# Moving the second expert block's weight load and the last norm's vectors, and narrowing two counting scatters, in a hybrid attention / Hyena / MoE layer

## What was changed

SyncE loads the weights of expert 0 into slot 1 and then those of expert 1 into slot 0 when the out-projection is done, and its loop begins with block 2. ScalarE issues the loads of the last norm's two vectors behind the first gate activation instead of ahead of it. The two counting scatters write 16 columns a row into a small DRAM tensor of their own instead of whole rows of 1024 behind the outputs.

```diff
+        cleared_d = dram("cleared_rows", [2 * P, 16])
...
                 if t == NLAT:
                     sp.wait_ge(sem("mix_product"), NTILE)
-                    load_gate_up(1, slice(0, 1))
-                    load_down(1, slice(0, 1))
+                    for s in (1, 0):
+                        load_gate_up(s, slice(1 - s, 2 - s))
+                        load_down(s, slice(1 - s, 2 - s))
...
-            with sp.Fori(0, pairs) as i:
+
+            def load_expert(s, b):
+                e = sp.value_load(control[0:1, bass.ds(b, 1)], min_val=0, max_val=NEXP - 1)
+                sp.wait_ge(sem("up_product"), b)
+                load_gate_up(s, bass.ds(e, 1))
+                e = sp.value_load(control[0:1, bass.ds(b, 1)], min_val=0, max_val=NEXP - 1)
+                sp.wait_ge(sem("block_done"), b)
+                load_down(s, bass.ds(e, 1))
+
+            with sp.Fori(0, pairs - 1) as i:
                 for u in range(2):
-                    e = sp.value_load(control[0:1, bass.ds(2 * i + u + 1, 1)], min_val=0, max_val=NEXP - 1)
-
-                    sp.wait_ge(sem("up_product"), 2 * i + u + 1)
-                    load_gate_up(u, bass.ds(e, 1))
-                    e = sp.value_load(control[0:1, bass.ds(2 * i + u + 1, 1)], min_val=0, max_val=NEXP - 1)
-                    sp.wait_ge(sem("block_done"), 2 * i + u + 1)
-                    load_down(u, bass.ds(e, 1))
+                    load_expert(1 - u, 2 * i + u + 2)
+            load_expert(1, 2 * pairs)
...
             for u in range(2):
-                send_rows(u, clear_row[:, u:u + 1])
+                pool.indirect_dma_start(
+                    out=cleared_d[:, :], out_offset=bass.IndirectOffsetOnAxis(ap=clear_row[:, u:u + 1], axis=0),
+                    in_=ybuf[:, u, 0:16], in_offset=None,
+                    bounds_check=last_cleared, oob_is_err=False).then_inc(sem(f"y_scattered{u}"), 16)
...
+            def gate(s, count):
+                ...
+            gate(1, 1)
             act.wait_ge(sem("h2_stored0"), 16 * 5)
             act.wait_ge(sem("h2_stored1"), 16 * 4)
             act.dma_start(ln2_g, I["ln2_g"].partition_broadcast(P)).then_inc(sem("ln2_loaded"), 16)
             act.dma_start(ln2_b, I["ln2_b"].partition_broadcast(P)).then_inc(sem("ln2_loaded"), 16)
-
-            def gate(s, count):
-                ...
-            gate(1, 1)
...
-            for rows, first in ((slot_row[:, 0:1], 2 * T), (clear_row[:, 0:1], 2 * T + P), (clear_row[:, 1:2], 2 * T + 2 * P)):
+            for rows, first in ((slot_row[:, 0:1], 2 * T), (clear_row[:, 0:1], 0), (clear_row[:, 1:2], P)):
```

More of the change, by code:

```diff
@@ L729, in _ @@
             last_token, last_row = pool.to_reg(T - 1), pool.to_reg(2 * T + 4 * P - 1)
+            last_cleared = pool.to_reg(2 * P - 1)
             def gather_rows(s, b, count):
@@ L1058, in _ @@
             pairs = act.value_load(control[0:1, 60:61], min_val=1, max_val=(MAX_BLOCKS - 1) // 2)
[L1060 to L1063, removed]
             def gate(s, count):
@@ L1070, in _ @@
             gate(1, 1)
+            act.wait_ge(sem("h2_stored0"), 16 * 5)
+            act.wait_ge(sem("h2_stored1"), 16 * 4)
+            act.dma_start(ln2_g, I["ln2_g"].partition_broadcast(P)).then_inc(sem("ln2_loaded"), 16)
+            act.dma_start(ln2_b, I["ln2_b"].partition_broadcast(P)).then_inc(sem("ln2_loaded"), 16)
             with act.Fori(0, pairs) as i:
```

## The computation

```python
def hier_moe(x, grp_w, grp_b, exp_w, exp_b, w_gate, w_up, w_down):
    ...
    gl = (xt @ grp_w + grp_b).astype(jnp.float32)
    pg = jax.nn.softmax(gl, axis=-1)
    g_idx = jnp.argmax(gl, axis=-1)
    ...
    vals, idx = lax.top_k(sel, TOP_K_INNER)
    w = pg_top[:, None] * jax.nn.softmax(vals, axis=-1)
    expert_id = g_idx[:, None] * EXPERTS_PER_GROUP + idx
    ...
    for e in range(N_EXPERTS):
        h = jax.nn.silu(xt @ w_gate[e]) * (xt @ w_up[e])
        y = y + combine[:, e:e + 1] * (h @ w_down[e])

# in trunk_layer
    mix = jnp.concatenate([attn..., hyo...], axis=-1) @ p['w_out'][l]
    x = layer_norm(DEEPNORM_ALPHA * x + g1 * mix, p['ln1_g'][l], p['ln1_b'][l])
    h2 = x * (1 + sc2) + sh2
    moe = hier_moe(h2, ...)
    x = layer_norm(DEEPNORM_ALPHA * x + g2 * moe, p['ln2_g'][l], p['ln2_b'][l])
```

## Where the time went without the edit

| what | before |
|---|---|
| median of 3 runs | 1671.89 us |
| profiled execution, its own time / span | 1672.83 / 1671.0 us |
| TensorE busy | 1498.2 us (90%) |
| granted TensorE clock, mean | 0.941 |
| DMA, mean over the span | 138 GB/s |
| block 0's weights issued by SyncE | 1168.45, 1168.83, 1169.31 |
| last h2 store issued | 1177.53 |
| block 1's weights issued | 1211.87, 1212.32, 1213.97 |
| ln2 vectors issued by ScalarE | 1213.66, 1214.06 |
| GpSimd: gather of block 0; two counting scatters | 1213.09; 1214.54, 1215.86 |
| GpSimd: gather of block 1; first scatter of the loop | 1218.00; 1220.06 |
| block 2's weights issued | 1236.76, 1237.19, 1241.10 |

### Its profile

The page is one execution under the profiler, slowest core; times in us unless marked ns, Lnnn a source line. Parts: engine busy times, 40 slices in busy tenths (PEclk is TensorE's granted clock), DMA queues, the critical chain, the costliest instruction groups (busy, mean ns, idle before and its releaser), DMA issues. The chain is left out here.

```text
span 1671.0 us, 22627 instructions
## 1 busy us (share of the span) xinstructions
PE 1498.2 (90%) x8510; PEld 1082.8 (65%) x8510; DVE 944.3 (57%) x1557; ACT 370.2 (22%) x710; POOL 368.1 (22%) x623
## 2 busy tenths in 40 slices
PE   6689988999997899948999997999469999999985
PEld 2457766444444788737888874555458888888852
DVE  3768876366644999985656653443723333333316
ACT  2453342111110111125665551010000000000004
POOL 0330330011110000000231317746122222122114
PEclk9699999999998899969999997999579999999998
DMA  9412123233322212230000004111278998998845
GB/s 294 165 66 89 42 76 117 67 115 126 113 82 79 69 59 64 69 111 1 2 1 1 2 1 163 64 64 53 86 275 320 330 334 326 330 333 328 306 172 216
DMA packets 102965, 230.28 MB, mean 138 GB/s; under 512 B 12807, under 2 KB 70727, under 8 KB 94120
## 3 DMA queue, kind: packets, MB, share of 16 engines
q1 hardware_dynamic: 78968, 195.86, 32.8%
q0 software_dynamic: 10960, 20.80, 3.5%
q10 hardware_dynamic: 12960, 12.59, 2.2%
HBM read 204.66 MB, written 40.01 MB: 146 GB/s over the span
## 5 line engine op out<-in xcount | busy, mean ns | idle before, releaser
L1093 PE MATMUL PS<-buffer 128*128 128x128 f32 (+7 forms) x5638 | 1256.4, 380 | 90.3 <-DVE buffer L1578 26.5
L1093 PEld LDWEIGHTS PS<-buffer 128*128 128x128 f32 (+2 forms) x5638 | 870.6, 195 | 446.9 <-issue 310.9
L1578 DVE TENSOR_TENSOR buffer<-buffer 128x256 f32<-128x256 f32 (+15 forms) x452 | 260.8, 601 | 18.3 <-ACT buffer L944 4.6
L1096 PE MATMUL PS<-buffer 128*128 128x128 f32 x1176 | 166.4, 284 | 47.2 <-DVE buffer L1578 24.2
L1096 PEld LDWEIGHTS PS<-buffer 128*128 128x128 f32 x1176 | 137.6, 155 | 76.7 <-issue 48.9
L1578 DVE TENSOR_TENSOR buffer<-PS,buffer 128x512 f32<-128x512 f32 (+3 forms) x143 | 94.4, 689 | 134.3 <-PE PS L1093 119.0
L1578 DVE TENSOR_TENSOR buffer<-buffer,PS 128x256 f32<-128x256 f32 (+3 forms) x55 | 27.6, 502 | 205.8 <-PE PS L1093 195.2
L1998 DVE TENSOR_SCALAR_CACHE_REDUCE buffer<-PS 128x1152 f32<-128x1152 f32 (+1 forms) x72 | 89.2, 1239 | 40.1 <-PE PS L1093 39.4
L986 ACT ACTIVATE buffer<-buffer 128x1152 f32<-128x1152 f32 (+1 forms) x72 | 83.7, 1163 | 102.5 <-DVE buffer L1998 102.5
L1067 ACT ACTIVATE buffer<-PS 128x256 f32<-128x256 f32 x33 | 12.6, 383 | 372.7 <-PE PS L1093 317.1
L2014 DVE COPY buffer<-PS 128x640 f32<-128x640 f32 x64 | 52.8, 825 | 60.4 <-PE PS L1096 60.3
(11 more groups left out here) (165 smaller groups left out, 937.7 us busy)
## 6 DMA issues: line engine op xcount, KB each, us to landing
buffer<-in_exp_w_gate SPq DMA_DIRECT2D x33, 1024.0 KB
buffer<-in_exp_w_up SPq DMA_DIRECT2D x33, 1024.0 KB
buffer<-in_exp_w_down SPq DMA_DIRECT2D x33, 1024.0 KB
buffer<-in_w_mod SPq DMA_DIRECT2D x24, 1024.0 KB, 5.9
filter_spectra<-buffer ACTq DMA_DIRECT2D x88, 128.0 KB, 1.7
buffer<-filter_spectra SPq DMA_DIRECT2D x44, 256.0 KB, 2.6
buffer<-in_w_in SPq DMA_DIRECT2D x9, 1024.0 KB, 5.2
buffer<-expert_outputs SPq DMA_DIRECT2D x4, 1536.0 KB, 17.9
```

Source lines behind the costliest of these rows:

```text
L1093: return nc.tensor.matmul(out, lhsT, rhs, start=start, stop=stop)
L1096: return nc.tensor.transpose(out, in_, ident)
L1578: return dve.tensor_tensor(out, a, b, op)
```

## Forecast, written ahead of the run

The prediction took one gather to bound the kernel at the expert stage's start; its wait falling from 10.8 to about 4.4 us, 6.4 us less with little given back, gave 1665.5 us, range 1662.8 to 1667.8.

## Measured

The edit hardly moved the run time (-0.36%).

In the comparison of both kernels the change takes the time to 0.9964 of before, 95% interval 0.995 to 0.9978: 6.0 us less on 1671.89 us (3.7 to 8.4), which is 1665.9 us. The changed kernel's seven runs have a median of 1668.49 us (1664.36 to 1672.03); seven runs of the kernel before, three of them those shown ahead, have 1672.9 us (1671.75 to 1675.48), so the two medians differ by 4.4 us. The changed kernel's runs spread over 7.7 us, and 19 later runs of the kernel before over 6.4 us. That is more than the gain, so a single run of one against a single run of the other says little.

The account below looks back on a forecast made before the run.

Parts of the forecast that it names:

- The main cause: Start of expert stage: bound by the first gather's 10.82 us beside weights, vectors and clearing rows; wait falls 6.4 us.
- 4.4 predicted: First gather's wait, nearly alone on the DMA engines: about 4.4 us, as the loop's same gather landed in 4.5 at best.
- The step that missed: Beside the first gather: 1 MB of clearing rows counted among the traffic filling the DMA engines, cut to 16 KB.
- Nothing given back: Moved loads cost little: last h2 store lands near 1190, over 20 us before the gather; vectors fall into the first product.
- A bonus of up to 3 us: TensorE's restart after the gather: up to 3 us more gone if shorter idle kept full clock; same slow restart expected.
- The rival: First gather: 10.8 us its own cost, scattered reads, and vectors delay third block's weights; 1672 us; chance within 0.2%: 0.05.

## Looking back

### Why the prediction was right, and where a step missed

**The main cause, as forecast.** TensorE stood still at the start of the expert stage because the first gather shared the DMA engines with 3 MB of the second block's weights and 1 MB of the last norm's vectors. With both out of the way the gather took 4.21 instead of 10.82 us from issue to use, against 4.4 predicted, and from the issue to the end of the kernel it was 7.0 us less (457.9 to 450.9). The comparison gives 0.9964 (0.995 to 0.9978), that is 6.0 us and 1665.9 us, where 6.4 us and 1665.5 us were forecast.

**Which part did it.** With the weights moved alone the wait was 6.72 us, with everything but the weights 8.02 us, so the weights are worth 4.1 us alone and 3.8 us on top of the rest. With the vectors moved alone it was 8.86 us, so they are worth 2.0 us alone, and 2.7 us on top of the weights (6.72 to 4.07). Each of these waits comes from one profile; two profiles of the unchanged kernel differ by 0.31 us. The whole times cannot part them: the weights alone gave 4.7 us (2.8 to 6.7), everything but the weights 3.9 us (1.8 to 5.9), and the intervals overlap.

**The step that missed: the 1 MB of scattered zeros as part of the contention.** The prediction listed it beside the weights and vectors. With the scatters narrowed alone the wait stayed at 10.55 us, and with weights and vectors moved but the scatters left whole it was 4.07 us, no longer than with the whole change. They stand behind the gather in its own queue: by an estimate 0.19 MB of them had moved when the gather of the kernel before landed (0.39 MB in its queue less 0.20 of its own). One difference stays open: beside the weights, with the vectors moved, the wait was 8.86 us with whole rows scattered and 8.02 us with narrow ones, more than the 0.31 us. The sum was not hurt, because it went by the gather's time alone and not by megabytes.

**Not foreseen: how the gather is slowed.** Two fifths of it are a late start. Alone on the engines the gather's first packet was served 1.75 us after its issue and the rest took 2.5 us. In the kernel before the first packet came after 4.4 us, 2.7 us later, and the rest took 6.4 us. With the weights alone beside it the first packet came after 4.5 us, with the vectors alone after 3.7 us. Only then do the queues take turns: 195, 191 and 191 packets in the kernel before, 166 and 170 with the vectors alone beside it, but 269 and 203 with the weights alone.

**A size that came out by luck.** The 4.4 us were those of the fastest of 32 gathers in the loop, whose median is 6.3 us. It was a gather for another block, and the number of rows of neither was known: block 0 has only 49 of 128. That it fitted to 0.2 us is in part luck.

**Nothing given back, as forecast.** The last h2 store landed at 1192.5 (about 1190 forecast), 25.8 us ahead of its reader, and the expert loop kept its step of 11.49 us with the vectors loading under the first product.

**The clock.** A bonus of up to 3 us was held possible if the shorter idle time kept TensorE at full clock (2.4 GHz). It did not: the granted clock was 0.50, the lower level of 1.2 GHz, in the window in which the gather landed, and the first product took 9.41 us against 9.34, at a mean of 0.78 in both kernels. What the slow restart costs can be read in the changed kernel. The eight transposes took 1.99 us at 0.50 and 0.88 us in the next block at 1.00, and the 64 matmuls of the first product took 9.4 us against 7.3 us. Together that is an estimate of 3.2 us that is still there.

**The rival fell.** It held that 10.8 us were the gather's own cost. Alone on the engines the same rows took 4.21 and 4.07 us.

**The range was narrow for single runs.** It was 1662.8 to 1667.8 us, while the changed kernel's runs go from 1664.36 to 1672.03 us. The three times known at first, 1671.75 to 1672.05 us, did not show this spread: 19 later runs of the same unchanged kernel go from 1671.79 to 1678.14 us. The comparison puts the middle at 1665.9 us, inside the range; the bare median, 1668.49 us, lies outside.

### What to carry to other kernels

A transfer that an engine waits for should find the other DMA queues empty: issue large loads that are not urgent early enough to be finished, or only after it. Here the gather was not served while packets of another queue were under way, even those of a load issued 0.56 us after it, and then took turns with them. Judge such a move by the wait itself, from issue to first use, and by the time from there to the end; here the rest of the kernel moves the total by more than the gain. Bytes behind the critical transfer in its own queue cost it nothing once the other queues were empty (4.07 us with 1 MB of them, 4.21 us with 16 KB).

### What the runs showed of the hardware that was not expected

- The first gather, issued while weight loads run on another queue, is not served at all for 4.4 to 4.5 us (in the kernel before, and with the weights alone beside it), although it needs only 0.20 MB and its first packet comes after 1.75 us when the engines are free. The vectors' load was late too: its first packet came 3.7 us after its issue beside the weights, and 1.0 us without them. It is not so for every gather beside weights: the one of the loop issued at 1567.39 us in the kernel before landed after 5.3 us, though weights took 0.91 MB in its first 5 us. What makes the difference was not tested.
- An indirect gather that skips rows moves only the bytes of what is left: 49 rows of 4 KB, and still 4.21 us, at 50 GB/s. The skipped rows seem to leave small packets (95 under 512 B, as many as 79 skipped rows and 16 engines). By the fit of the Trainium skill, DMA: Bandwidth & Descriptors, section "Anatomy of one DMA — SWDGE (gpsimd) path" (about 2.0 us and the bytes at 436 GB/s), an estimate for 0.20 MB would be 2.5 us. The 4.21 us here count from the start of the GpSimd instruction, which itself is busy for 1.15 us, so the two may not be the same stretch; from the gather's first packet to its landing it took 2.5 us.
- Eight profiles issue that gather between 1209.57 and 1218.31 us. They fall into two kinds from about 30 us on. Three have 81 matmuls from 29 to 36 us and issue the gather at 1213.09 or earlier; five have 53 to 57 and issue it at 1214.59 or later. The unchanged kernel is in both kinds, and so are kernels with the weights moved. The granted clock is 1.00 in that window in all eight. What sets this is open.
